# Attention stage of a hybrid layer: the output projection's first quarter is issued after the recurrence's level products of the same head

## The edit

In turns 1 to 7 the list `STEPS` holds, at head 2, "score", "wo" quarter 0 of the tile before, "h" round 2 of the next tile, "attn" of head 0. The change puts "h" ahead of "wo". All three engines walk the same list, so TensorE issues the level products before the 12 matmuls of the quarter, and VectorE does the level round's work before the quarter's residual addition. In turn 8 there is no "h", so nothing moves there. Quarters 1 to 3 stay where they were, and no instruction is added or removed.

```diff
@@ -480,12 +480,14 @@
                 STEPS.append(("hf", i, 0))
             if i and side:
                 STEPS.append((side, i - 1, 0))
-            if i and hd in WO_AT[i]:
+            if i and hd in WO_AT[i] and hd != 2:
                 STEPS.append(("wo", i - 1, WO_AT[i][hd]))
             if hd == 6 and i + 1 < NT:
                 STEPS.append(("q", i + 1, 0))
             if i + 1 < NT and hd < rounds(i + 1):
                 STEPS.append(("h", i + 1, hd))
+            if i and hd == 2:
+                STEPS.append(("wo", i - 1, WO_AT[i][hd]))
             if hd >= 2:
                 STEPS.append(("attn", i, hd - 2))
             if i == 0:
```

## The computation

```python
o_lat = attend(q_lat, q_rope, ckv, krope)                       # 8 heads, chunk mask
o_mla = jnp.einsum('bshc,chv->bshv', o_lat, w_uv).reshape(B, S, MLA_WIDTH)
o_hg, s_new = _hgrn2(hq, hf, hi, hg, lb, hg_gnorm, s0)          # 4 heads, gated scan
h = h + jnp.concatenate([o_mla, o_hg], axis=-1) @ w_o           # 1024 x 1024
h = h + _hier_moe(_rmsnorm(h, ffn_norm), ...)
```

## Baseline

| what | before |
|---|---|
| median of 3 runs | 1196.34 us |
| the profiled execution's own time | 1192.97 us |
| span in the profile | 1191.2 us |
| PE (TensorE) busy | 1065.0 us, 89% |
| DVE (VectorE) busy | 697.3 us, 59% |
| ACT (ScalarE) busy | 524.0 us, 44% |
| POOL (GpSimd) busy | 345.4 us, 29% |
| chain that ended last | PE 60%, DMA 14%, DVE 9%, issue 7%, ACT 6% |
| attention turns 1 to 7, by the trace | about 366 to 712 us of the span |

### Profiler output for the unedited kernel

One profiled execution on the slowest core, in us unless ns is written; L12 is line 12 of the kernel. 1 busy time (PEld: TensorE's weight loads), 2 busy tenths in 40 slices (PEclk: granted clock), 3 DMA queues, 4 the chain that ended last, 5 costly groups with the idle time before them and its releaser, 6 DMA issues.

```text
span 1191.2 us, 17980 instructions
## 1 busy us (share of the span) xinstructions
PE 1065.0 (89%) x5777; PEld 861.4 (72%) x5777; DVE 697.3 (59%) x1326; ACT 524.0 (44%) x1025; POOL 345.4 (29%) x368
## 2 busy tenths in 40 slices
PE   5999999998987899999999999974999999999950
PEld 4889889984555677777778777763777887888840
DVE  4330610118665767576565655448777777778867
ACT  4432421213542333323333333313787888888823
POOL 3100510000541111111110101201655565656755
PEclk9999999999988999899999999996999999999985
DMA  8340141123579686565655444844888777766677
GB/s 278 115 164 1 45 126 65 45 76 71 192 269 346 225 318 242 182 230 198 205 200 194 162 164 150 298 155 158 290 322 303 267 266 263 283 256 259 254 246 271
DMA packets 88356, 242.82 MB, mean 204 GB/s; under 512 B 14224, under 2 KB 30048, under 8 KB 78048
## 3 DMA queue, kind: packets, MB, share of 16 engines
q0 software_dynamic: 23328, 122.17, 28.9%
q1 hardware_dynamic: 63904, 117.42, 28.0%
q10 hardware_dynamic: 1056, 2.36, 0.6%
HBM read 243.31 MB, written 48.94 MB: 245 GB/s over the span
## 4 chain that ended last, share of the span: by engine, by line
PE 60%; DMA 14%; DVE 9%; issue 7%; ACT 6%; POOL 2%; SPq 0%; POOLq 0%; ACTq 0%; DVEq 0%
DMA below<-in_w 9%; PE ps L1078 5%; PE ps L2195 4%; PE ps L2196 4%; PE ps L2197 4%; PE ps L931 4%; PE ps L949 3%; PE ps L1119 3%; PE ps L1027 3%; PE ps L2190 3%; PE ps L2189 3%; PE ps L2191 3%; PE ps L1120 3%; PE ps L1123 3%; DVE low L1845 2%
## 5 line engine op out<-in xcount | busy, mean ns | idle before, releaser
L1845 DVE TENSOR_TENSOR low<-below,high 128x1024 fp32r<-128x1024 f32 x128 | 156.4, 1260 | 30.0 <-ACT high L1542 24.8
L1641 PE MATMUL ps<-high 128*128 128x512 f32 x384 | 156.8, 408 | 9.0 <-DVE low L1855 5.8
L1517 POOL TENSOR_TENSOR low<-below,high 128x1024 fp32r<-128x1024 f32 x62 | 128.2, 2069 | 89.8 <-ACT high L1562 88.7
L1642 PE MATMUL ps<-low,high 128*128 128x512 f32 x384 | 151.3, 394 | 0.0
L1643 PE MATMUL ps<-high,low 128*128 128x512 f32 x384 | 151.3, 394 | 0.0
L1542 ACT ACTIVATE high<-below 128x1024 fp32r<-128x1024 f32 x128 | 129.9, 1069 | 33.8 <-DMA below<-in_w 33.7
L655 ACT ACTIVATE arena<-ps 128x512 f32<-128x512 f32 (+8 forms) x100 | 50.0, 509 | 171.8 <-PE ps L931 171.4
L931 PE MATMUL ps<-arena 128*128 128x128 f32 (+4 forms) x613 | 93.9, 276 | 8.0 <-ACT arena L655 2.2
L799 POOL DMA_DIRECT2D high<-wo_dram x34 | 18.6, 547 | 282.2 <-PE ps L1123 269.8
L1641 PEld LDWEIGHTS ps<-high 128*128 128x128 f32 x384 | 72.9, 190 | 25.9 <-issue 9.1
L931 PEld LDWEIGHTS ps<-arena 128*128 128x128 f32 (+4 forms) x613 | 71.2, 148 | 25.5 <-issue 18.1
(11 more groups left out here) (251 smaller groups left out, 2215.5 us busy)
## 6 DMA issues: line engine op xcount, KB each, us to landing
below<-in_w SPq DMA_DIRECT2D x128, 512.0 KB
high<-wo_dram POOLq DMA_DIRECT2D x36, 1024.0 KB, 6.0
low<-wo_dram POOLq DMA_DIRECT2D x36, 1024.0 KB, 8.4
below<-in_w POOLq DMA_DIRECT2D x64, 512.0 KB
y_dram<-arena SPq DMA_DIRECT2D x32, 512.0 KB
arena<-in_x_prompt SPq DMA_DIRECT2D x15, 512.0 KB
below<-in_w_in SPq DMA_DIRECT2D x14, 512.0 KB, 7.8
out<-arena SPq DMA_DIRECT2D x9, 512.0 KB, 2.8
```

The costliest lines, as they stand in the source:

```text
L1517: pool.tensor_tensor(w2_lo[s % UN][:, c], w2_in[:, c], w2_hi[s % UN][:, c].bitcast(F32), ALU.subtract).then_inc(s_w2lo, 1)
L1641: pe.matmul(out, x_hi, w_hi, start=start, stop=False)
L1642: pe.matmul(out, x_hi, w_lo, start=False, stop=False)
L1845: dve.tensor_tensor(chunk(w13_lo[j], c), chunk(w13_in, c), chunk(w13_hi[j], c).bitcast(F32), ALU.subtract).then_inc(s_w13lo, 1)
```

## Forecast, written ahead of the run

The prediction took TensorE to bound the kernel where the change acts. Losses of 17.0 us over seven turns, less 2 us given back, plus 1 us in each of two short turns, were netted to 16 us: 1212 us, between 1204 and 1217.

## On the chip

The kernel now needs 2.6% more time.

The kernel with the change takes 1227.41 us (median of 6 runs, 1223.84 to 1233.11) against 1195.03 us before (median of 6, 1192.88 to 1204.78): ratio 1.0262, 95% interval 1.0230 to 1.0294. That is 31 to 32 us slower, twice the forecast 16 us and outside the range of 1204 to 1217 us. The direction was right.

What follows compares the result with a forecast made beforehand.

Steps and rivals of the forecast that it cites:

- TensorE bounds this stage, and the quarter fills a time in which the level product can't start: Turn 5, head 2: TensorE busy 89% of the span; score product ends 556.20, level product's operands ready only at 559.45.
- Each of six turns loses 2.6 us: At head 2, TensorE waits 3.25 us without the quarter, 0.64 of it idle before: 2.6 us lost in each turn.
- Turn 1 loses 1.4 us: In turn 1 the score product ends at 371.58 and the operands are ready at 373.00: 1.4 us lost.
- About 0.3 us a turn come back in smaller waits: TensorE's small waits behind the attention's copies and exponentials shrink once it comes later: 2 us back in all.
- Quarter 2 waits longer for its weights in the short turns: Its weight load starts when quarter 0 ends, now about 1.0 us later: 1 us lost in each of two turns.
- Net, 16 us: Whole kernel: the forecast loss after all terms, giving 1212 us; chance 0.90 for slower by over 0.5%.
- Faster, if VectorE's level rounds set the pace: Seven turns: VectorE spared up to 2 us waiting each, perhaps 1.4 kept, 1186 us; chance 0.04 for faster by over 0.5%.

## Afterwards

### Why the prediction was right in its direction and wrong in its size

The change makes the kernel 2.6% slower, 1227.4 us against 1195.0 us. The main cause is one hole in TensorE's work in each of turns 1 to 7, 3.40 us in turn 5, with a lower clock behind it. TensorE asks for the recurrence's level product right after the score product of head 2, but VectorE frees its PSUM bank and has its operands ready only behind its half of step "wot"; the output projection's quarter, which used to fill that time, now comes afterwards. The numbers that show it: with the operands made ready 2.8 us sooner on VectorE, and TensorE in the changed order, the kernel took 1198.2 us, ratio 1.0003 to before; with matmuls in the hole whose result nobody reads, which kept the clock at 1.00 in turns 2 to 7 and left the level product where it was, it took 1217.9 us, ratio 1.0170. So of the 2.6%, about 1.7 points are the hole with the little that follows from it (the low clock of turn 1 is still in them), and about 0.9 points are the clock (0.4 to 1.5 by the two intervals, an estimate).

Point by point:

- *TensorE bounds this stage, and the quarter fills a time in which the level product can't start.* Right. In turn 5 the level product started 4.72 us after the score product before the change and 4.67 us after it.
- *Each of six turns loses 2.6 us, the idle time that the moved quarter leaves behind.* The hole was nearly as forecast: TensorE's idle time in front of these steps in turn 5 went from 0.65 to 3.40 us, by 2.75 us, and in turn 4 by 3.20 us. **The step that failed is the price of it.** The forecast charged the idle time alone and counted the moved quarter at the rate that it had before, 0.23 us from matmul to matmul. Behind the hole the granted clock fell from 1.00 (2.4 GHz) to a mean of 0.72 over the 6 us with the quarter in turn 5, and to 0.58 over 7.1 us in turn 7, close to the level of 1.2 GHz, and matmuls started 0.43 us apart. Turn 5 lost 4.4 us, turns 6 and 7 5.5 and 5.6 us. With matmuls in the hole turns 5 and 6 lost 2.84 and 2.82 us: the forecast 2.6 and hardly more. Over the seven turns of the profiled executions the lower clock made 14.2 us of the 35.0 us lost, and the forecast had nothing for it.
- *Turn 1 loses 1.4 us.* Too little. TensorE was idle 2.00 us there, and the level product behind it took 1.94 us for what takes 0.99 at the full clock; VectorE's rows, 1.58 us behind those of before at head 2, were 4.83 us behind at head 4: 3.3 us lost. (Another 2.4 us of this turn's loss fell behind its last head at a low clock; the run with the new order on VectorE alone, which cost nothing, lost 1.5 us there in the same way, so it can't be put down to the change with certainty.)
- *About 0.3 us a turn come back in smaller waits.* Not borne out. In turn 5 VectorE's rows ran 25.99 to 26.01 us behind those of before from head 3 to the last head: what was lost at head 2 stayed lost, and so it was in turns 2, 6 and 7, to 0.1 us. Turn 3 took 1.36 us less behind its last head than before, and turn 4 0.48 us less ahead of head 2; the run that left TensorE's order alone shows 0.66 and 0.45 us of the same. The likely reason, argued and not tested: a copy or exponential that TensorE waits for is itself released by TensorE's work just before, so the wait comes along with the delay.
- *Quarter 2 waits longer for its weights in the short turns, 2 us in all.* Right in kind, a little too large: the wait went from 0.29 to 1.13 us in turn 1 and from 0.25 to 0.58 us in turn 2, 1.2 us together.
- *Net, 16 us.* The forecast's own terms, 17.0 less 2 plus twice 1, make 17 us; the slip of 1 us changes nothing in the outcome.
- *Faster, if VectorE's level rounds set the pace and are spared up to 2 us of waiting for the quarter in each turn.* Not so. Before the change VectorE waited 1.99 us for that sum in turn 1 and not at all in turns 2 to 7. With the new order on VectorE alone the time was 1197.7 us, ratio 1.0008; with the new order on TensorE alone it was 1228.6 us, the full loss.

The clock could have been read in the trace of before. In turn 1 the level products of head 1 stood behind an idle stretch of 4.13 us, and they and the quarter after them paid for it:

```profile
369.02 2.08 PE L1021 MATMUL ps<-arena 128*128 128x256 f32 x4 [4.13 <-DVE arena L1198]
```

These four level products took 2.08 us; in turn 5, behind a wait of 0.34 us, the same four took 1.13 us. And the stretch from 368 to 377 us, the quarter in it, had a mean clock of 0.62:

```profile
368.00:377.00 9.00, 7.98 (x30) 5.89 (x30) 5.46 (x18) 1.38 (x7) 0.69 (x2) 0.62 0.94 337
```

The hole that was forecast for the other turns, 3.25 us, is shorter than that one, but the row is reason enough to give a lower clock behind it a price and a chance.

The Trainium skill, page "TensorE: Matmul & The Clock Gate", section "HAM oscillation — how this bites in real kernels", describes a loop whose waits for DMA let the clock fall each time, so that each burst of matmuls starts slowly. This case's trace agrees: in turns 5 and 7 the idle stretch, here a wait for VectorE, was followed by a mean clock of 0.72 and 0.58, with 1.00 for the rest of the turn.

What stays open: how the 20.8 us that the filled kernel lost in the seven turns divide to the last microsecond. TensorE's added idle time at head 2 by the two traces is some 19 us (2.0 us in turn 1, 3.2 us in turn 4, and 2.75 us or a hundredth more in each of the other five), quarter 2's longer wait for its weights in turns 1 and 2 accounts for 0.9 us in that kernel, and its turn 1 still ran its level product in 1.94 us, at the low level. Open too is which idle stretches bring the clock down: with the matmuls put behind the wait for the bank, stretches of 2.53 to 2.79 us did so in three turns of six.

### What to carry to other kernels

Work that stands between two dependent steps of the bounding engine may be what hides the other engine's part of the chain: before moving it, read when the operands of the step behind it are ready, and count the difference as a hole. Then price the hole twice, once as idle time and once as the slower clock of what comes behind it, from a place in the same trace where the engine has stood idle as long. And a step moved ahead gains only together with its producer: here one swap on VectorE took the whole loss back.

### What the runs showed of the hardware that was not expected

- The clock's part depends on where the drop falls. With a hole of 3.40 us in turn 5 the level product still ran at the full rate (1.06 us for eight) and the drop came in the quarter's third matmul; with 3.46 us in turn 7 the level product itself took 1.94 us. The two holes are nearly equal, the losses are 4.4 and 5.6 us.
- The length of an idle stretch alone doesn't tell whether the clock falls behind it. In a run with the unread matmuls put behind the level product's wait for its bank instead of in front of it (1233.4 us), the same six matmuls took 2.84 us, the full rate, behind 2.68, 2.74 and 2.76 us of idle time (turns 3, 5 and 6), and 4.54, 4.54 and 4.46 us behind 2.66, 2.53 and 2.79 us (turns 2, 4 and 7).
